# Feed-forward blocks of a two-layer encoder: 18 of 22 tile pairs as seven half-size products, output products in four groups between the pairs

## The chip, the cores and the metric

The kernel runs on one core of a Trainium2 chip. The metric is the device time of one launch in microseconds; lower is better. The engines are TensorE (PE, with its weight loads listed apart as PEld), VectorE (DVE), ScalarE (ACT), GpSimd (POOL) and SyncE (SP), which here only starts transfers.

## What is computed

One step of a two-layer encoder on 544 tokens (512 of a prompt and 32 of a sample, side by side), with 1024 features per token, in float32. Each layer has a feed-forward block, a token-mixing part, a cross attention and a second feed-forward block, each followed by a layer norm. The change is in the feed-forward blocks, of which there are four in a launch (`f1` and `f2` of layers 0 and 1):

```python
D_MODEL = 1024
D_FF = 2816
def swiglu(x, w_in, w_out):
    gate, up = jnp.split(x @ w_in, 2, axis=-1)
    return (jax.nn.silu(gate) * up) @ w_out
def trunk_layer(x, ...):
    x = layer_norm(ALPHA * x + 0.5 * swiglu(x, lw['w_ffn1_in'], lw['w_ffn1_out']), g[0], b[0])
    ...
    x = layer_norm(ALPHA * x + 0.5 * swiglu(x, lw['w_ffn2_in'], lw['w_ffn2_out']), g[3], b[3])
```

## The kernel before

**Layout.** Features lie on the 128 partitions and tokens in the free dimension: x is 8 feature tiles of 128 x 544, the hidden layer of a feed-forward block is 22 tiles (`FC`) of 128 x 544. The 544 tokens are two halves of 272 (`TH`). A matmul is always 128 x 128 weights against 128 x 272 values, into one of the eight PSUM banks; the banks are used in four pairs, one bank for each half. `bank_free[b]` counts how often pair b has been read out, and `freed(...)` is a wait for such a count.

**Precision by three products.** Weights and values are split into a high part (`WH`, `XH`, `HH`) and the rest (`WL`, `XL`, `HL`). Every product is hi x hi, hi x lo and lo x hi: three matmuls for each weight tile and half.

**Weights.** They come from HBM as chunks of eight 128 x 128 tiles (128 x 1024, 512 KB) into five slots (`WR`). SP refills a slot as soon as TensorE has done with it (`w_used`). For each chunk ScalarE writes the high part (`WH<-WR`), then GpSimd writes the low part over the raw chunk (`WL<-WR,WH`, line 374). Both are counted by `hi_ready` and `lo_ready`, for which TensorE waits.

**A feed-forward block.** `ffn_in` takes 44 chunks: a gate chunk and an up chunk for each of the 22 hidden tiles, 48 matmuls each (8 weight tiles, 2 halves, 3 products). The first four chunks (`quad`) run together, as the features come out of the layer norm. The gate goes to one PSUM pair and the up part to the next. ScalarE takes silu of the gate pair, VectorE (`gated`) multiplies it with the up pair and splits the result into `HH` and `HL`. `ffn_out` then takes 22 chunks of output weights: 8 output tiles of 22 weight tiles each, one after the other. VectorE adds each output tile to the residual `Y` (`residual`, line 1563) and gathers sums for the layer norm, which begins before the last output tile is done (`SPLIT`, `second_half`).

**Order.** There is no scheduler. Each engine runs its own list in the order in which it is written, and waits on semaphores; an engine never takes a later instruction ahead of one that waits.

Of the kernel before, what the change touches and what calls it, by code (L numbers as in the profile page):

```python
# [20 lines left out]
F32 = mybir.dt.float32  # L21
# [7 lines left out]
KC = D // 128  # L29
# [5 lines left out]
L = 2  # L35
# [34 lines left out]
USES = [{"f1i": 21, "f1o": 4, "win": 5, "memk": 2, "memv": 2, "wo": 3, "cq": 1, "co": 3, "f2i": 21, "f2o": 4},  # L70
        {"f1i": 21, "f1o": 3, "win": 4, "memk": 2, "memv": 2, "wo": 3, "cq": 1, "co": 2, "f2i": 21, "f2o": 3},
        {"f1i": 1, "win": 1, "cg": 4, "memk": 2, "cq": 1, "f2i": 1}, {"f1i": 1, "win": 1, "cg": 4, "memk": 2, "cq": 5, "co": 1, "f2i": 1}]
# [4 lines left out]
SPLIT = [(7,), (6, 7), (6, 7), (7,)]  # L77
# [10 lines left out]
ENDS = [("f1o", m, 22 * m + 21) for m in range(7)]  # L88
# [4 lines left out]
ENDS += [("f2o", m, 22 * m + 21) for m in range(7)]  # L93
INSIDE = [(n, m) for n, m, t in ENDS if t % 8 != 7]
ENDS = {(n, m): t for n, m, t in ENDS}

# [13 lines left out]
NAME = ("f1o", "wo", "co", "f2o")  # L110


CO_PAIR = (3, 0, 1, 0, 1, 0, 1, 0)


def build(nc, io):
    with ExitStack() as ctx:
# [44 lines left out]
        HH = place("HH", FC * T, F32R)  # L162
        HL = place("HL", FC * T, F32R)
        end = at[0]
        assert end <= nc.sbuf_top
# [96 lines left out]
        def ch(c, h):  # L262
# [8 lines left out]
        names = ("const_in small_in x_in0 x_in1 x_in2 x_in3 x_hi x_ready x_done mem_in mem_hi mem_ready mem_st "  # L271
                 "group_end h_ready y_upd y_sq q_add sums_ok sums_hi stats_ready half_mm y_last sq_last st_s st_q st_rd var rstd ln_d y_fin "
                 "hist_in caches_in gla_in pooled pool_mm pool_hi pool_lo kr_ready krp_ok krot_mm "
                 "rq_sq rq_mm rq_v rq_r ck_in latr_hi lat_ready tanh_r gq_ok z_in z_mm z_abs z_l B_ok eb_ok kdE kd_sub kd_ok "
                 "kdt_mm kdt_ok ds_mm ds_rd sb_ok lv_e lv_x lv_E lv_mm lv_sel o_mm o_ok o_sq o_ms o_v o_r o_y o_hi o_lo "
                 "v_mm v_a v_d qh_mm qh_ok q_mm k_mm qk_ok gv_mm vt_ok sc_mm mx_ok exp_ok p_ok pt_mm pt_a pt_d pv_mm pv_hi pv_lo "
                 "ta_ok pl_mm pl_rd tb_ok ml_mm ml_rd smp_mm smp_sel tc_ok m_ok mx_hi mx_lo "
# [28 lines left out]
        def pair(name, m):  # L306

            if name != "co":
                return m % 2, m // 2
            return CO_PAIR[m], CO_PAIR[:m].count(CO_PAIR[m])  # L310

# [8 lines left out]
        def qk_read(l, kind, i):  # L320

            return S["qk_ok"], l * len(QK) + QK.index((kind, i)) + 1

# [41 lines left out]
        @block.gpsimd  # L365
        def _(pool):

            for s in range(FIRST, SLOTS):
                pool.wait_ge(hi_ready[s], 1)
                pool.tensor_tensor(WL[s][:, :], WR[s][:, :], WH[s][:, :].bitcast(F32), ALU.subtract).then_inc(lo_ready[s], 1)  # L370
            with pool.Fori(1, L * ROUNDS) as q:
                for s in range(SLOTS):
                    pool.wait_ge(hi_ready[s], q + 1)
                    pool.tensor_tensor(WL[s][:, :], WR[s][:, :], WH[s][:, :].bitcast(F32),  # L374
                                       ALU.subtract).then_inc(lo_ready[s], 1)
# [3 lines left out]
        def _(pe):  # L379
# [129 lines left out]
            def ffn_in(l, name, n, between=None):  # L509
                quad(l, name, n, XH, XL, between)  # L510
                settle(pe)
                with pe.Fori(0, 4) as q:
                    for u in range(5):
                        for e in (0, 1):
                            j = CBASE[name] + 4 + 2 * u + e
                            pe.wait_ge(bank_free[e], l * UL[e] + UBASE[e][name] + q * 5 + u + 2)
                            s = j % SLOTS
                            n_ = l * ROUNDS + j // SLOTS + 2 * q
                            pe.wait_ge(hi_ready[s], n_ + 1)
                            tiles = chunk_tiles(2 * e, XH, XL)  # L520
                            for i, outs, first, last in tiles:
                                w = WH[s][:, i * 128:(i + 1) * 128]
                                for out, xh, xl in outs:
                                    mm(out, w, xh, first, False)
                                for out, xh, xl in outs:
                                    mm(out, w, xl, False, False)
                            pe.wait_ge(lo_ready[s], n_ + 1)
                            for i, outs, first, last in tiles:
                                w = WL[s][:, i * 128:(i + 1) * 128]
                                for out, xh, xl in outs:  # L530
                                    m = mm(out, w, xh, False, last)
                            m.then_inc(w_used[s], 1)

# [32 lines left out]
            n_of = {"f1o": 0, "wo": 1, "co": 2, "f2o": 3}  # L566

            def ffn_out(l, name, n, f):
# [1797 lines left out]
```

## Time and profile before

| what | value |
| --- | --- |
| time, median of 3 runs | 2875.93 us (2875.4 to 2876.94) |
| span of the profiled execution, first to last instruction | 2872.9 us |
| what lies around it, against the median | 3.0 us |
| TensorE busy | 2841.5 us, 99%, 22522 matmuls |
| VectorE busy | 1069.4 us, 37% |
| ScalarE busy | 940.7 us, 33% |
| GpSimd busy | 1080.6 us, 38% |

The profile comes from an execution of its own, whose total was not recorded apart from its span; it is put here as its span and the 3.0 us that separate the span from the median. Matmuls overlap in the trace, so the time of one is read from the distance between two starts and not from its listed duration. In rows of the trace the first number is the start in microseconds from the span's start and the second the time taken, in microseconds; a row with x2 or more covers several instructions.

### The profile page before, as it was taken

Reading aid. Unit: us, or ns where it says so; the run is one execution under the profiler, and the core shown is the slowest. Engines: PE = TensorE matmul, PEld = TensorE weight load, DVE = VectorE, ACT = ScalarE, POOL = GpSimd, SP = SyncE. Lnnn points to the kernel's source line nnn. Section 1 sums busy time; section 2 is a strip of 40 time slices with the busy share of each in tenths; the row PEclk is TensorE's granted clock in tenths of the full one; section 3 lists DMA queues with packets and bytes.
Section 4 is the critical chain, followed back from the end, with each engine's and each line's share of the span. In section 5 each row is a group of like instructions: output and inputs, shape, how many; then the busy total and the mean of one; then the engine's idle time right before and its main releaser. Section 6 shows DMA issues by size and latency. Waiting matters only on the chain.

```text
span 2872.9 us, 53835 instructions
## 1 busy us (share of the span) xinstructions
PE 2841.5 (99%) x22522; PEld 2751.0 (96%) x22522; DVE 1069.4 (37%) x1910; ACT 940.7 (33%) x1428; POOL 1080.6 (38%) x451
## 2 busy tenths in 40 slices
PE   8999999999999999999999999999999999999997
PEld 8999999799999899999999999987999998999997
DVE  3111255655436451112341111566555364511113
ACT  3222244522335352222342222444223353522223
POOL 3433324134372233334343333331343723333431
PEclk9999999999999999999999999999999999999999
DMA  4222222122362122222222222221223521222222
GB/s 159 86 87 88 89 67 93 45 89 90 96 206 74 52 81 88 85 84 87 88 85 87 88 88 89 84 84 39 87 90 103 198 67 58 82 84 86 87 89 69
DMA packets 75705, 257.08 MB, mean 89 GB/s; under 512 B 10704, under 2 KB 15696, under 8 KB 74256
## 3 DMA queue, kind: packets, MB, share of 16 engines
q1 hardware_dynamic: 68432, 240.66, 26.5%
q10 hardware_dynamic: 7104, 13.94, 1.3%
q8 instruction: 133, 2.18, 0.3%
q14 instruction: 36, 0.29, 0.0%
HBM read 246.70 MB, written 7.87 MB: 89 GB/s over the span
## 4 chain that ended last, share of the span: by engine, by line
PE 92%; DVE 3%; DVEq 2%; issue 1%; ACT 1%; DMA 0%; ACTq 0%; PEldq 0%
PE PS L384 91%; DVEq L1640 1%; DVE Y L1560 1%; PE PS L737 1%; ACT LNT L1099 0%; DVE O L1563 0%; DVE XL L1560 0%; PE PS L1036 0%; DVE LNT L1563 0%; DVEq L1890 0%; DVE LNT L1601 0%; DVEq L2098 0%; DVE P L1898 0%; DVE LNT L1610 0%; DMA WR<-in_w 0%
## 5 line engine op out<-in xcount | busy, mean ns | idle before, releaser
L374 POOL TENSOR_TENSOR WL<-WR,WH 128x1024 fp32r<-128x1024 f32 x445 | 1075.4, 2424 | 1736.0 <-ACT WH L1099 1735.8
L384 PE MATMUL PS<-XH,WH 128*128 128x272 f32 x4192 | 924.8, 291 | 11.8 <-DVE XL L1560 11.1
L384 PE MATMUL PS<-XL,WH 128*128 128x272 f32 x4192 | 916.0, 288 | 0.0
L384 PEld LDWEIGHTS PS<-XH,WH 128*128 128x128 f32 x4192 | 678.2, 188 | 21.4 <-issue 9.4
L1099 ACT ACTIVATE WH<-WR 128x1024 fp32r<-128x1024 f32 x450 | 473.9, 1056 | 678.4 <-DMA WR<-in_w 668.4
L384 PEld LDWEIGHTS PS<-XL,WH 128*128 128x128 f32 x4192 | 679.1, 189 | 0.8 <-issue 0.5
L384 PE MATMUL PS<-XH,WL 128*128 128x272 f32 x4192 | 643.4, 288 | 0.0
L384 PEld LDWEIGHTS PS<-XH,WL 128*128 128x128 f32 x4192 | 571.9, 188 | 0.0
L1560 DVE TENSOR_TENSOR LNT<-LNT,PS 128x544 f32<-128x544 f32 x88 | 63.5, 721 | 783.0 <-PE PS L384 749.6
L1099 ACT ACTIVATE LNT<-PS 128x544 f32<-128x544 f32 (+4 forms) x174 | 102.3, 598 | 718.7 <-PE PS L384 703.3
L384 PE MATMUL PS<-HL,WH 128*128 128x272 f32 x1408 | 299.0, 289 | 0.0
L384 PE MATMUL PS<-HH,WH 128*128 128x272 f32 x1408 | 298.0, 288 | 0.0
L384 PEld LDWEIGHTS PS<-HH,WH 128*128 128x128 f32 x1408 | 225.9, 189 | 0.2
L384 PEld LDWEIGHTS PS<-HL,WH 128*128 128x128 f32 x1408 | 224.6, 188 | 0.2
L1563 DVE SCALAR_TENSOR_TENSOR Y<-PS,Y 128x544 f32<-128x544 f32 (+1 forms) x76 | 47.8, 634 | 422.4 <-PE PS L384 422.2
L384 PE MATMUL PS<-HH,WL 128*128 128x272 f32 x1408 | 197.2, 288 | 0.0
L384 PEld LDWEIGHTS PS<-HH,WL 128*128 128x128 f32 x1408 | 184.5, 188 | 0.0
L1560 DVE TENSOR_TENSOR Y<-Y,LNT 128x272 f32<-128x272 f32 x256 | 118.4, 499 | 15.8 <-ACT LNT L1099 3.7
L1099 ACT ACTIVATE LNT<-LNT 128x272 f32<-128x272 f32 (+3 forms) x64 | 36.6, 572 | 173.7 <-DVEq L1991 106.2
L1560 DVE TENSOR_TENSOR LNT<-LNT 128x544 f32<-128x544 f32 (+3 forms) x76 | 79.6, 1047 | 27.9 <-ACT LNT L1099 25.7
L1099 ACT ACTIVATE Y<-Y,SMALL 128x272 f32<-128x272 f32 x128 | 77.0, 602 | 4.0 <-DVE Y L1560 3.7
L1099 ACT ACTIVATE XH<-Y,SMALL 128x272 fp32r<-128x272 f32 x112 | 68.6, 612 | 26.4 <-DVE Y L1560 18.6
(246 smaller groups left out, 2902.2 us busy)
## 6 DMA issues: line engine op xcount, KB each, us to landing
WR<-in_w SPq DMA_DIRECT2D x450, 512.0 KB, 3.5
MRAW<-in_mem ACTq DMA_DIRECT2D x2, 1024.0 KB, 4.8
MKs<-in_memk_in ACTq DMA_DIRECT2D x2, 1024.0 KB, 7.2
MVs<-in_memv_in ACTq DMA_DIRECT2D x2, 1024.0 KB, 11.1
out_mem_k<-MKp ACTq DMA_DIRECT2D x2, 1024.0 KB, 6.7
out_mem_v<-MVp ACTq DMA_DIRECT2D x2, 1024.0 KB, 9.0
out_y<-Y SPq DMA_DIRECT2D x3, 544.0 KB, 3.0
Y<-in_x ACTq DMA_DIRECT2D x2, 544.0 KB, 6.6
```

The lines of the kernel that those rows point to most:

```text
L374: pool.tensor_tensor(WL[s][:, :], WR[s][:, :], WH[s][:, :].bitcast(F32), ALU.subtract).then_inc(lo_ready[s], 1)
L384: return pe.matmul(out, lhsT, rhs, start=start, stop=stop, skip_group_check=True)
L737: pe.transpose(PS[:, 3 * e + bank, o + (i - kb) * 128:o + (i - kb + 1) * 128], p[:, po:po + 128], IDENT)
L1099: return act.activation(out, in_, func, **kw)
L1560: return ve.tensor_tensor(out, a, b, op)
L1563: return ve.scalar_tensor_tensor(out, a, sc, b, op0, op1)
L1640: ve.drain()
```

## The change

Per feed-forward block, the first 4 of the 22 pairs of hidden tiles (`PLAIN`) are computed as before. For each of the other 18 pairs, the weights form a 2 x 2 block matrix (gate and up by the two halves of the 1024 features), and x another (the two feature halves by the two token halves). The four output blocks are formed from seven block products (Strassen's scheme in its form with shared sums) and not from eight: `seven` issues them, `product` is one of them with 4 weight tiles, 3 matmuls each. The sums of x blocks (`TR`, split into `TX` and `TL`) are formed once per feed-forward block (`features`), the sums of weight blocks (`SR`, split into `SH` and `SL`, and one written over the up chunk itself) once per pair (`sums`, `up_lo`, `sums_lo`), all on VectorE. The seven results are put together in PSUM, by two copies of ScalarE (`PA`, `PB`) and by adds of VectorE. The low part of an up chunk moves from GpSimd to VectorE.

The output products are cut along the hidden tiles into four groups of 4, 5, 5 and 8 tiles (`KS`). The chunks of the first three are issued one by one between the pairs, in PSUM pairs 2 and 3 (`out_chunk`), and each partial output tile is added to `Y` by one more VectorE instruction; the last group (8 chunks) follows the last pair like a projection. `ORDER` says what follows what: pairs 4 to 8 with the 4 chunks of group 0 behind the first four of them; pairs 9 to 13 each with a chunk of group 1; pairs 14 to 18 each with a chunk of group 2; pairs 19, 20 and 21 with none. The layer norm's `SPLIT` is now (6, 7) at all four places. The loops of the feed-forward blocks are written out.

```diff
+PLAIN = 4
+KS = (4, 5, 5, 8)
+H0 = (0, 4, 9, 14)
+ORDER = []
+for _g, _ks in enumerate((range(4, 9), range(9, 14), range(14, 22))):
+    for _c, _i in enumerate(_ks):
+        ORDER.append(("in", _i, 0))
+        if _c < KS[_g]:
+            ORDER.append(("out", _g, _c))
...
 GpSimd
+                for j in range(FIRST if l == 0 else 0, CHUNKS):
+                    if j + 1 in gates_of_pairs:
+                        continue
+                    s, n = chunk_at(l, j)
+                    if j in gates_of_pairs:
+                        pool.wait_ge(*weights_summed(l, *gates_of_pairs[j], 2))
+                    pool.wait_ge(hi_ready[s], n + 1)
                     pool.tensor_tensor(WL[s][:, :], WR[s][:, :], WH[s][:, :].bitcast(F32),
                                        ALU.subtract).then_inc(lo_ready[s], 1)
...
 TensorE
+            def product(l, bank, hi, lo, o, xh, xl, k0, width, x0, first, last, then=None):
...
+                pe.wait_ge(hi_sem, hi_n)
+                for k in range(4):
+                    w = wh[:, o + k * 128:o + (k + 1) * 128]
+                    mm(out, w, xh[:, xs[k]], first and k == 0, False)
+                    mm(out, w, xl[:, xs[k]], False, False)
+                pe.wait_ge(lo_sem, lo_n)
+                for k in range(4):
+                    m = mm(out, wl[:, o + k * 128:o + (k + 1) * 128], xh[:, xs[k]], False, last and k == 3)
...
+                pe.wait_ge(*freed(l, 1, name, use))
+                product(l, 2, up_hi, up_lo, 0, TX, TL, 0, TH, 0, True, True, S["ff_mm"])
+                product(l, 3, sum_hi, sum_lo, 0, TX, TL, 4, TH, 0, True, True, S["ff_mm"])
+                pe.wait_ge(*freed(l, 0, name, use))
+                product(l, 0, gate_hi, gate_lo, 0, XH, XL, 0, T, 0, True, True, S["ff_mm"])
+                product(l, 1, sum_hi, sum_lo, 512, TX, TL, 8, TH, 0, True, True, S["ff_mm"])
+                pe.wait_ge(*part_formed(l, name, i, "r"))
+                product(l, 2, sum_hi, sum_lo, 1024, XH, XL, 4, T, TH, False, True, S["ff_mm"])
+                product(l, 3, up_hi, up_lo, 512, TX, TL, 12, TH, 0, False, True, w_used[su])
+                pe.wait_ge(*copied(l, name, i, "p1"))
+                product(l, 0, gate_hi, gate_lo, 512, XH, XL, 4, T, 0, False, True, w_used[sg])
...
+                for m in range(m0, m1 + 1):
+                    b = 2 + m % 2
+                    ps = [p for p in range(c * 8, c * 8 + 8) if p // K == m]
+                    if ps[0] % K == 0:
+                        pe.wait_ge(*freed(l, b, name, 2 + 4 * g + m // 2))
+                    tiles = [(p % 8, halves(2 * b, HH, HL, (H0[g] + p % K) % HN), p % K == 0, p % K == K - 1) for p in ps]
+                    part(l, j, tiles, w_used[j % SLOTS] if m == m1 else S["group_end"])
...
 ScalarE, for each pair i
+                        act.wait_ge(*product_done(l, name, i, "p5"))
+                        f(PB, PS[:, 2, 0:TH], ACT.Copy).then_inc(S["ff_copy"], 1)
+                        act.wait_ge(*product_done(l, name, i, "p1"))
+                        f(PA, PS[:, 0, 0:TH], ACT.Copy).then_inc(S["ff_copy"], 1)
+                        if i + 1 < FC:
+                            gate_hi(i + 1)
+                            up_hi(i + 1)
+                            sums_hi_(i + 1)
...
+                        f(LNT[2][:, 0:TH], PS[:, 0, 0:TH], ACT.Silu).then_inc(bank_free[0], 1)
+                        act.wait_ge(*freed(l, 1, name, use + 1))
+                        f(LNT[2][:, TH:T], C12, ACT.Silu).then_inc(S["ff_copy"], 1)
+                        act.wait_ge(*part_formed(l, name, i, "h"))
+                        f(HH[:, hidden(i)], LNT[3], ACT.Copy).then_inc(S["ff_copy"], 1)
+                        if i + 1 < FC:
+                            out_hi(i + 1)
...
 VectorE, sums of the weights of pair i
+                        if i > PLAIN:
+                            ve.wait_ge(*product_done(l, name, i - 1, "p3"))
+                        settle(ve)
+                        tt(SR[:, 0:512], a11, a21, ALU.subtract)
+                        ve.drain()
+                        tt(a21, a21, a22, ALU.add).then_inc(S["ff_sum"], 1)
+                        ve.drain()
+                        tt(SR[:, 512:1024], a21, a11, ALU.subtract)
+                        ve.drain()
+                        tt(SR[:, 1024:1536], a12, SR[:, 512:1024], ALU.subtract).then_inc(S["ff_sum"], 1)
...
+                    plain(0)
+                    plain(1)
+                    features()
+                    sums(PLAIN)
+                    plain(2)
+                    up_lo(PLAIN)
+                    sums_lo(PLAIN)
+                    plain(3)
+                    for kind, a, c in ORDER:
+                        if kind == "out":
+                            for m in range(KC):
+                                if ((m + 1) * KS[a] - 1) // 8 == c:
+                                    ve.wait_ge(*group_end(l, name + "o" + str(a), m))
+                                    settle(ve)
+                                    y = Yf[:, m * T:(m + 1) * T]
+                                    stt(two(y), banks2(4 + 2 * (m % 2)), 0.5 / ALPHA, two(y), ALU.mult,
+                                        ALU.add).then_inc(bank_free[2 + m % 2], 1)
+                            continue
...
```

On TensorE, the second chunk of output group 1, which stands behind pair 10, reads as follows in the changed program. `WH_60` and `WL_59` are its chunk; `HH` and `HL` are hidden tiles; `bank_free2` and `bank_free3` are waits for PSUM pairs 2 and 3. The first rows end output tile 1, the middle ones are the whole of output tile 2, the last ones the first weight tile of output tile 3; rows that differ only in repeating are left out:

```order
L489 MATMUL PS<-HH,WH_60 128x272 [waits w_hi2]
...
L489 MATMUL PS<-HH,WL_59 128x272 [waits w_lo2]
L489 MATMUL PS<-HH,WL_59 128x272 x3
L489 MATMUL PS<-HH,WH_60 128x272 [waits w_hi2,bank_free2]
...
L489 MATMUL PS<-HH,WL_59 128x272 [waits w_lo2]
L489 MATMUL PS<-HH,WL_59 128x272 x9
L489 MATMUL PS<-HH,WH_60 128x272 [waits w_hi2,bank_free3]
L489 MATMUL PS<-HH,WH_60 128x272
L489 MATMUL PS<-HL,WH_60 128x272 x2
...
L489 MATMUL PS<-TX,WH_63 128x272 [waits w_hi3,bank_free1]
```

Output tiles 1 and 3 both lie in PSUM pair 3, and both have matmuls in this one chunk; before, output tiles took turns on pairs 0 and 1 with 22 weight tiles to each.

On VectorE, the stretch from the same chunk's predecessor to the chunk itself reads as follows in the changed program (`WR_61` and `WR_64` are the up and gate chunk of the next pair):

```order
L1741 TENSOR_TENSOR LNT<-LNT,PS 128x272 [waits ff_copy,ff_mm] x2
L1741 TENSOR_TENSOR SR<-WR_64,WR_61 128x512 [waits ff_mm,w_landed3,w_landed4]
L1741 TENSOR_TENSOR WR_61<-WR_61 128x512
L1741 TENSOR_TENSOR SR<-WR_61,WR_64 128x512
L1741 TENSOR_TENSOR SR<-WR_64,SR 128x512
L1741 TENSOR_TENSOR LNT<-LNT,PS 128x544 [waits w_used0]
L1741 TENSOR_TENSOR WL_62<-WR_61,WH_63 128x1024 [waits w_hi3]
L1741 TENSOR_TENSOR SL<-SR,SH 128x1536 [waits ff_hi]
L1741 TENSOR_TENSOR LNT<-LNT 128x272
L1741 TENSOR_TENSOR LNT<-LNT 128x544 [waits bank_free0,ff_copy]
L1741 TENSOR_TENSOR HL<-LNT,HH 128x544 [waits ff_copy]
L1744 SCALAR_TENSOR_TENSOR Y<-PS,Y 128x544 [waits group_end] x2
```

In the program before, one hidden tile has these rows on VectorE:

```order
L1560 TENSOR_TENSOR LNT<-LNT,PS 128x544 [waits bank_free0,w_used2]
...
L1679 COPY HH<-LNT 128x544
...
L1560 TENSOR_TENSOR HL<-LNT,HH 128x544
```

The work of a pair on VectorE goes from three instructions to eleven, and the additions of finished output tiles to `Y` (the last row) stand behind all of them.

## Rows read from the trace of the kernel before

**Rows 1.** The page: the span, and busy time of each engine.
```profile
span 2872.9 us, 53835 instructions
PE 2841.5 (99%) x22522; PEld 2751.0 (96%) x22522; DVE 1069.4 (37%) x1910; ACT 940.7 (33%) x1428; POOL 1080.6 (38%) x451
```

**Rows 2.** Busy time by engine in a stretch inside `ffn_in`: length, busy (instructions), clock, DMA.
```profile
2520.00:2560.00 40.00, 40.00 (x320) 40.00 (x319) 5.67 (x9) 8.50 (x11) 14.37 (x6) 1.00 0.25 80
```

**Rows 3.** Timeline, TensorE: matmuls of two halves by turns, then of one half alone.
```profile
105.70 0.41 PE L384 MATMUL PS<-XH,WH 128*128 128x272 f32 x2
105.95 0.42 PE L384 MATMUL PS<-XL,WH 128*128 128x272 f32 x2
...
2842.80 0.29 PE L384 MATMUL PS<-HH,WH 128*128 128x272 f32 x1
2842.93 0.28 PE L384 MATMUL PS<-HL,WH 128*128 128x272 f32 x1
```

**Rows 4.** Groups by form, VectorE: busy us, mean ns of one, idle before.
```profile
L1560 DVE TENSOR_TENSOR LNT<-LNT,PS 128x544 f32<-128x544 f32 x88 | 63.5, 721 | 783.0 <-PE PS L384 749.6 <-ACT LNT L1099 33.4
L1560 DVE TENSOR_TENSOR HL<-LNT,HH 128x544 f32 x80 | 58.1, 726 | 11.7 <-issue 0.3
L1560 DVE TENSOR_TENSOR LNT<-LNT 128x272 f32<-128x272 f32 x16 | 7.1, 442 | 1.2
L1560 DVE TENSOR_TENSOR WL<-WR,WH 128x1024 fp32r<-128x1024 f32 x3 | 3.6, 1222 | 0.7 <-ACT WH L1099 0.7
```

**Rows 5.** Groups by form, ScalarE and GpSimd.
```profile
L1099 ACT ACTIVATE WH<-WR 128x1024 fp32r<-128x1024 f32 x450 | 473.9, 1056 | 678.4 <-DMA WR<-in_w 668.4 <-issue 7.5 <-DVE MVp L2117 2.2
L1099 ACT ACTIVATE LNT<-Y 128x544 f32<-128x544 f32 x52 | 34.0, 654 | 74.8 <-DVEq L1575 74.7
L1099 ACT ACTIVATE MMH<-MRAW 128x2048 fp32r<-128x2048 f32 x2 | 3.8, 1901 | 0.0
L374 POOL TENSOR_TENSOR WL<-WR,WH 128x1024 fp32r<-128x1024 f32 x445 | 1075.4, 2424 | 1736.0 <-ACT WH L1099 1735.8
```

**Rows 6.** Timeline, VectorE and GpSimd side by side, token mixing.
```profile
686.76 0.72 DVE L1563 SCALAR_TENSOR_TENSOR MT<-LNT,PS 128x544 f32<-128x544 f32 x1 [2.23 <-PE PS L384]
687.57 2.16 DVE L1560 TENSOR_TENSOR MIX<-LNT,MT 128x544 f32<-128x544 f32 x1
...
686.77 2.38 POOL L374 TENSOR_TENSOR WL<-WR,WH 128x1024 fp32r<-128x1024 f32 x1 [0.63 <-ACT WH L1099]
```

**Rows 7.** Timeline, VectorE, one hidden tile of `ffn_in`.
```profile
106.07 0.72 DVE L1560 TENSOR_TENSOR LNT<-LNT,PS 128x544 f32<-128x544 f32 x1 [9.87 <-PE PS L384]
106.99 0.45 DVE L1679 CAST HH<-LNT 128x544 f32 x1 [0.20 <-issue]
107.59 0.72 DVE L1560 TENSOR_TENSOR HL<-LNT,HH 128x544 f32 x1 [0.15 <-issue]
```

**Rows 8.** Timeline, VectorE and ScalarE, start of a feed-forward block.
```profile
1053.67 0.72 DVE L1560 TENSOR_TENSOR LNT<-LNT,PS 128x544 f32<-128x544 f32 x1 [2.73 <-ACT LNT L1099]
...
1056.62 1.06 ACT L1099 ACTIVATE WH<-WR 128x1024 fp32r<-128x1024 f32 x1 [3.17 <-DMA WR<-in_w]
```

**Rows 9.** Busy time by engine behind the last matmuls; the clock stands before the DMA share.
```profile
2858.00:2859.00 1.00, 0.72 (x4) 0.29 (x2) 0.93 (x4) 0.70 (x2) 0.00 (x0) 1.00 0.00 0
2861.00:2862.00 1.00, 0.00 (x0) 0.00 (x0) 0.89 (x2) 0.27 (x1) 0.00 (x0) 0.73 0.17 57
2862.00:2863.00 1.00, 0.00 (x0) 0.00 (x0) 0.74 (x2) 0.50 (x2) 0.00 (x0) 0.50 0.00 0
```

**Rows 10.** Timeline, TensorE, the first matmuls of the kernel.
```profile
7.40 0.57 PE L384 MATMUL PS<-XH,WH 128*128 128x272 f32 x1 [7.40 <-DVE XL L1560]
8.00 0.43 PE L384 MATMUL PS<-XH,WH 128*128 128x272 f32 x1
8.22 0.43 PE L384 MATMUL PS<-XL,WH 128*128 128x272 f32 x1
...
11.75 0.29 PE L384 MATMUL PS<-XH,WH 128*128 128x272 f32 x1
```

More of the change, by code:

```diff
@@ L159, in build @@
         W0 = at[0]
[L162 to L165, printed above, removed]
+        HH = place("HH", HN * T, F32R)
+        HL = place("HL", HN * T, F32R)
+        TLO = at[0]
+        TR = place("TR", 16 * TH)
+        TL = nc.alloc_sbuf_tensor_at("TL", [128, 16 * TH], F32R, offset=TLO)
+        TX = place("TX", 16 * TH, F32R)
+        SLO = at[0]
+        SR = place("SR", 3 * 512)
+        SL = nc.alloc_sbuf_tensor_at("SL", [128, 3 * 512], F32R, offset=SLO)
+        SH = place("SH", 3 * 512, F32R)
+        end = W0 + 2 * FC * T * 4
+        assert at[0] <= end <= nc.sbuf_top
+        PA, PB, RSUM, UA = (LN_[:, i * TH:(i + 1) * TH] for i in range(4))
+        C12, C22 = LN_[:, 4 * T:4 * T + TH], LN_[:, 4 * T + 2 * TH:4 * T + 3 * TH]
+        CPAIR = LN_[:, 4 * T:4 * T + 2 * TH]
+        CUP = LN_[:, 4 * T + TH:4 * T + 3 * TH]
         at[0] = W0
@@ L507, in quad @@
                             one(i, 1, c, w_used[(j0 + i) % SLOTS] if c == KC - 1 else None)
[L509 to L532, printed above, removed]
             def norm_sums(n):
@@ new lines, in _ @@
+            n_of = {"f1": 0, "wo": 1, "co": 2, "f2": 3}
+            def product(l, bank, hi, lo, o, xh, xl, k0, width, x0, first, last, then=None):
+                (wh, hi_sem, hi_n), (wl, lo_sem, lo_n) = hi, lo
+                out = PS[:, bank, 0:TH]
+                xs = [slice((k0 + k) * width + x0, (k0 + k) * width + x0 + TH) for k in range(4)]
+                pe.wait_ge(hi_sem, hi_n)
[6 more added lines that the diff above has]
+                    m = mm(out, wl[:, o + k * 128:o + (k + 1) * 128], xh[:, xs[k]], False, last and k == 3)
+                if then is not None:
+                    m.then_inc(then, 1)
@@ L588, in proj_rest, with proj_end @@
+            def proj_end(l, name, n, parts, bank):
+                for m, (j, tiles) in zip((6, 7), parts):
+                    pe.wait_ge(*bank(m))
+                    part(l, j, of(0, tiles), S["half_mm"])
+                norm_sums(n)
+                second_half(l, n_of[name], parts)
             def proj_rest(l, name, n, H, Lo, start):
@@ L2288, in layout @@
     for n, wi, wo in (("f1", "w_ffn1_in", "w_ffn1_out"), ("f2", "w_ffn2_in", "w_ffn2_out")):
-        w[n + "i"] = groups(a[wi]).reshape(L, 2, FC, 128, -1).transpose(0, 2, 1, 3, 4).reshape(L, 2 * FC, 128, -1)
-        w[n + "o"] = packed(tiles_of(a[wo]).transpose(0, 1, 3, 2, 4))
+        gu = groups(a[wi])
+        out = tiles_of(a[wo]).transpose(0, 1, 3, 2, 4)
+        parts = [packed(out[:, :, H0[g]:H0[g] + KS[g]]) for g in range(3)]
+        chunks = [gu[:, p % 2 * FC + p // 2] for p in range(2 * PLAIN)]
+        for kind, i, c in ORDER:
+            chunks += [gu[:, FC + i], gu[:, i]] if kind == "in" else [parts[i][:, c]]
+        last = packed(np.stack([out[:, m, H0[3] + k] for m, k in TAIL_ORDER], 1))
+        w[n] = np.concatenate([np.stack(chunks, 1), last], 1)
     cuts = np.cumsum([0, 256, 256, 256, 32, 128, 128, 256, 16, 256, 3072])
```

370 lines of the change are left out of this document (251 added, 119 removed).

## Prediction

> **What bounds the kernel now.** I read the page first: TensorE is busy for 99% of the span, the other engines for less than 40% [rows 1]. Then a stretch inside `ffn_in`: 320 matmuls in 40.0 us with no gap at the full clock, while VectorE works 5.7 us, ScalarE 8.5 and GpSimd 14.4 [rows 2]. The price of a matmul is 125 to 126 ns (40.0 / 320 = 125.0, where one or two records may be missing; start to start 0.25 us for two [rows 3]). I use 125.7. It is the same where consecutive matmuls fill one bank only (2842.80 to 2842.93) as where they alternate [rows 3], so half-size products lose nothing there. A feed-forward block is 44 + 22 chunks of 48 matmuls, 398 us, and four of them are 55% of the time. The kernel is bound by the count of matmuls as long as nobody is late. So the question is what the change takes off TensorE, and who becomes late.
>
> **What is removed.** A pair costs 7 products x 12 = 84 matmuls where it cost 96. 12 x 125.7 ns = 1.51 us a pair, 18 pairs in each of four blocks: 864 matmuls, **108.6 us less**. Output products keep their 1056 matmuls a block. The page "TensorE: Matmul & The Clock Gate" of the Trainium skill, section "Back-to-back issue gap", gives N/2.4 + 2.5 ns for one matmul, 116 ns here, by which the saving would be 100 us. The rows have 125.7.
>
> **What is added on VectorE, and the chain it makes.** Time zero is the first matmul of a pair; each product takes 1.51 us, so the seven end at 1.51, 3.0, 4.5, 6.0, 7.55, 9.05 and 10.55. The weight sums of the next pair wait for the fifth product. From there VectorE has one list without slack, priced by width: 0.44 us for 272 columns, 0.73 for 544, 1.22 for 1024 with two SBUF inputs, 0.72 for 544 with one from PSUM [rows 4], so about 1.04 ns a column: 0.69 for 512 and 1.75 for 1536. A step that needs the one before adds 0.2 us, and a result of TensorE is picked up 0.37 us after the next chunk's first matmul started (105.70, 106.07) [rows 3, 7].
> The four dependent sums: 7.9 to 11.3. The add that frees PSUM pair 1: to 12.05. Now comes a lock: where GpSimd's 2.38 us instruction started at 686.77, VectorE's two-SBUF-input instruction issued at 687.57 took 2.16 us and ended 0.58 us after GpSimd, while the one with a PSUM operand kept its 0.72 [rows 6]. Alone, this form takes 0.73 [rows 4]. GpSimd starts the gate chunk's low part when the four sums are done (11.35) and needs 2.42 [rows 5], to 13.8. `up_lo` waits behind it and ends at 14.9, `sums_lo` at 16.6, the 272-wide add at 17.05, the product with silu at 18.0, ScalarE's high part (0.65 [rows 5]) at 18.7, `HL` at 19.5. Only then do the additions of output tiles to `Y` come: the first ends at about 20.25.
> The page "VectorE: DVE Perf Modes" of the Trainium skill (the errata table on SBUF-source operations) gives 58 cycles beside the columns, 0.34 us for 272 columns. By it the chain would be 0.9 us shorter and the sum below some 26 us smaller, about 2909. The row has 0.44, and the row decides.
>
> **Term 1: pairs behind pairs.** Between pairs 8 and 9, 19 and 20, 20 and 21 no output chunk stands. TensorE is at the next pair at 10.55, and gets PSUM pair 1 at 12.1 (1.55 late). After 8 matmuls (13.1) it needs the low part of the up chunk, there at 14.95 (1.85 late); the second product needs `SL` at 16.45, there at 16.65 (0.2). Together 3.6 us, and nothing of it comes back, since the next list is again counted from the fifth product. 12 such places: **+43 us**. Without the lock it is 1.8 each (22 us); I take the price with it, because rows 6 show just this pair of instructions. Elsewhere an output chunk (6.03 us) stands between, TensorE arrives at 16.6, and all of this is hidden.
>
> **Term 2: an output chunk that needs its own bank again.** In groups 1 and 2 (5 weight tiles to an output tile) the second chunk ends output tile 1 and begins output tile 3, and the fourth ends 4 and begins 6; each time the two share a PSUM pair. TensorE must wait for VectorE's addition of the first, and VectorE comes to it only behind the whole list of the pair. TensorE wants to go on at 10.55 + 7 x 0.754 = 15.85 in the second chunk and at 10.55 + 6 x 0.754 = 15.1 in the fourth, and gets the bank at 20.3: 4.45 and 5.2 us. Group 0 has whole output tiles in each chunk and is spared. 9.65 us a group, eight groups: **+77 us**. Without the lock 1.75 less at each place (49 in all).
>
> **Term 3: the start of a block.** Behind the first four chunks TensorE has four more of 6.03 us, 24.1 us of cover. In that time VectorE has two hidden tiles (to 4.5; in the trace the first starts right at 1053.67 [rows 8]), four sums of 1088 columns (5.5), two low parts of 2176 (4.8), four weight sums (3.4), a hidden tile (2.2), `up_lo` (1.2), `sums_lo` (1.75): to 23.4 if alone. GpSimd's low parts of three plain chunks and of the first gate chunk, 2.42 each, lock it out for 9.7 more: 33. The weights themselves come 3.1 us behind the release (1053.5 to 1056.62 [rows 8]) and are not last. `SL` is needed at 26.6, so TensorE is 6.3 late, and 0.7 later again because VectorE finishes another hidden tile before the first `RSUM`. 7 us, four times: **+28 us**. If VectorE and GpSimd interleaved perfectly it would be 0; if every instruction met the other, 40.
>
> **Term 4: the clock.** Behind the last matmul (about 2858.7) the granted clock stayed at 1.00 and fell to 0.50 within 2861 to 2862, some 2.75 us later [rows 9]. The waits of term 2 are longer than that. What a cold TensorE costs is seen at the start: matmuls 227 ns apart from 7.40 to 11.2, about 16 of them, then 125 [rows 10]: 16 x 0.1 = 1.65 us (there the granted clock reads 1.00, so the spacing is the witness). With a fall at 12 of the 16 waits, **+20 us**; 0 if none, 26 if all, and twice that if coming back takes longer.
>
> **Hidden.** ScalarE gains two 272-wide copies, one high part of 1536 (between 1.06 for 1024 and 1.90 for 2048 [rows 5]) and the high part of the hidden tile a pair: some 6 us in 10.6. It is ready before VectorE at every step above. The transfers are the same 66 chunks. `SPLIT` (6, 7) leaves 48 instead of 66 matmuls behind the first half of the layer norm; I put it at nothing, 3 us either way.
>
> **Sum.** Against the profiled execution (2872.9 span and 3.0 around it, 2875.9, equal to the median): 2875.9 - 108.6 + 43 + 77 + 28 + 20 = **2935 us**, 2.1% slower.
>
> **The rivals.**
> The clock holds: terms 1 to 3 stand, 2915. For it: the waits are only 2 us longer than the fall took, and the one fall shown is at the end of the kernel. 25%.
> The clock costs more: it falls in every long wait, comes back at twice the price, and falls at some of the shorter ones too: 2960 to 2980. 14%.
> The waits inside the output chunks do not appear, which is the rival on the other side: 2935 - 77 - 20 = 2838, faster. It decides at one point: VectorE's first addition to `Y` of that chunk would have to end by 15.1 and not at 20.3. Against it: both lists are in fixed order and `bank_free3` stands in front of output tile 3. 8%.
> GpSimd does not hold VectorE up here: the lock leaves all terms; term 1 becomes 22, term 2 becomes 49, term 3 near 0, clock 15: 2853, slightly faster. Rows 6 speak against it. 6%.
> The terms cancel to within 0.2% (which is also about what a measurement of this kernel tells from no change): 3%.
> My case, 2922 to 2950: 44%.
>
> **How the numbers follow.** Slower holds 44 + 25 + 14 and part of the smaller misjudgements, 0.84; faster 0.13; same 0.03. The likeliest case's time is 2935. The range from 2893 to 2972 takes in the clock's two ends and a third of term 2 or 3 gone wrong.
>
> **What would show it.** Step by step, in the profile after: 21658 matmuls at 125 to 126 ns; TensorE's share down to about 94%; in each feed-forward block four gaps of 4 to 5 us in front of a matmul on `HH` released by VectorE's addition to `Y`; three pairs of gaps of 1.5 to 2 us in front of a `TX` product; a late start of the first pair by 6 to 7 us; GpSimd's instruction beside a VectorE instruction on `WL` that takes over 2.4 us. The clock below 1.00 in slices with the long gaps. The prediction is wrong if output chunks run through in 6 us, if `WL` on VectorE takes 1.2 us beside GpSimd, or if other waits fill the pairs with an output chunk behind them, which I take as 16.6 us without a gap.

## The result and the profile after

| | before | after |
| --- | --- | --- |
| median | 2875.66 us (2875.26 to 2876.94, 4 runs) | 2937.43 us (2934.64 to 2938.16, 4 runs) |
| ratio, 95% interval | 1 | 1.0213 (1.0199 to 1.0228) |
| span of the profiled execution | 2872.9 us | 2936.3 us |
| mean granted clock of that execution | 0.998 | 0.980 |

The changed kernel is 2.1% slower, where 2935 us was forecast. The page after, its span, its busy times (to set beside [rows 1]), and the chain that ended last:

```profile
span 2936.3 us, 53539 instructions
PE 2797.9 (95%) x21690; PEld 2693.4 (92%) x21690; DVE 1787.3 (61%) x2674; ACT 1155.7 (39%) x1800; POOL 930.0 (32%) x379
PE 78%; DVE 10%; DVEq 7%; ACT 3%; issue 2%; ACTq 0%; DMA 0%; POOL 0%; PEldq 0%
```

TensorE has fewer matmuls, and yet a longer span: it no longer works without a break. VectorE, busy for 61% only, stands on the chain for 10%. A low share of busy time did not keep it from being the engine that TensorE waits for. The view of waits names two of its results (in total, times, longest), all of them in the feed-forward blocks:

```profile
PE PS L489 <- DVE Y L1744: 66.9, 16, 4.9
PE PS L489 <- DVE WL L1741: 22.0, 16, 1.7
```

One of the 16 long waits, on the three engines. This is group 1 of the first block, its second output chunk, the place of the order rows ahead. The pair before it started at 161.98. TensorE:

```profile
161.98 0.28 PE L489 MATMUL PS<-TX,WH 128*128 128x272 f32 x1
...
172.52 0.41 PE L489 MATMUL PS<-HH,WH 128*128 128x272 f32 x2
...
173.52 0.66 PE L489 MATMUL PS<-HH,WL 128*128 128x272 f32 x4
...
176.65 1.29 PE L489 MATMUL PS<-HH,WL 128*128 128x272 f32 x9
181.71 0.82 PE L489 MATMUL PS<-HH,WH 128*128 128x272 f32 x2 [3.76 <-DVE Y L1744]
...
183.23 0.43 PE L489 MATMUL PS<-TX,WH 128*128 128x272 f32 x1
183.46 0.43 PE L489 MATMUL PS<-TL,WH 128*128 128x272 f32 x1
...
187.09 0.37 PE L489 MATMUL PS<-TL,SH 128*128 128x272 f32 x1
187.30 0.29 PE L489 MATMUL PS<-TX,SH 128*128 128x272 f32 x1
187.42 0.29 PE L489 MATMUL PS<-TL,SH 128*128 128x272 f32 x1
```

VectorE and GpSimd at the same place:

```profile
169.93 0.69 DVE L1741 TENSOR_TENSOR SR<-WR,WR 128x512 f32<-128x512 f32 x1 [1.18 <-PE PS L489]
...
172.24 0.69 DVE L1741 TENSOR_TENSOR SR<-WR,SR 128x512 f32<-128x512 f32 x1
172.85 0.71 DVE L1741 TENSOR_TENSOR LNT<-LNT,PS 128x544 f32<-128x544 f32 x1
173.66 2.84 DVE L1741 TENSOR_TENSOR WL<-WR,WH 128x1024 fp32r<-128x1024 f32 x1
176.42 1.75 DVE L1741 TENSOR_TENSOR SL<-SR,SH 128x1536 fp32r<-128x1536 f32 x1
178.09 0.43 DVE L1741 TENSOR_TENSOR LNT<-LNT 128x272 f32<-128x272 f32 x1
178.73 0.72 DVE L1741 TENSOR_TENSOR LNT<-LNT 128x544 f32<-128x544 f32 x1 [0.21 <-issue]
180.29 0.72 DVE L1741 TENSOR_TENSOR HL<-LNT,HH 128x544 fp32r<-128x544 f32 x1 [0.83 <-ACT HH L1247]
180.94 1.35 DVE L1744 SCALAR_TENSOR_TENSOR Y<-PS,Y 128x544 f32<-128x544 f32 x2
...
173.01 2.41 POOL L479 TENSOR_TENSOR WL<-WR,WH 128x1024 fp32r<-128x1024 f32 x1 [5.99 <-DVE SR L1741]
```

Three things are to be seen. Output tile 1 has its last 12 matmuls from 172.52 on, the last four of them at 173.52, and is complete at about 174.2; VectorE comes to its addition to `Y` only at 180.94, behind a list that began at 169.93. TensorE covers the first part of that time with output tile 2 and stands from about 177.8 on. In that list `WL` takes 2.84 us where it takes 1.22 alone [rows 4], beside GpSimd's 2.41. And behind the wait TensorE's matmuls stand 0.227 us apart (183.23, 183.46) and not 0.125, until 187.30. The view of busy time by stretches says the same with the granted clock (the number ahead of the DMA share): full before the wait, half behind it, full again.

```profile
160.00:177.60 17.60, 17.60 (x143) 17.60 (x142) 12.27 (x14) 6.39 (x9) 4.81 (x2) 1.00 0.31 93
177.60:181.70 4.10, 0.35 (x3) 0.13 (x2) 3.05 (x6) 1.60 (x2) 0.53 (x1) 0.85 0.00 0
181.70:187.30 5.60, 5.59 (x25) 5.60 (x25) 0.58 (x1) 0.40 (x1) 1.83 (x1) 0.50 0.33 94
187.30:197.00 9.70, 9.70 (x79) 9.70 (x79) 4.56 (x8) 3.38 (x4) 0.92 (x1) 1.00 0.15 45
```

To find where the 63.4 us between the spans come from, I sorted the distances between the starts of consecutive matmuls, in both traces. The sizes of gaps and waits are such distances, from start to start; in the sums each is counted less the 0.126 us of an ordinary distance. A matmul counts as slow where the next starts 0.205 to 0.245 us later.

| in the trace after | measured | forecast |
| --- | --- | --- |
| 864 matmuls fewer (18338 of the 272-wide distances instead of 19202), ordinary distance 0.1255 us | -108.6 | -108.6 |
| term 1: 12 places, a gap of 1.23 us (1.58 at two of them) and one of 1.92 | +35.5 | +43 |
| term 2: 16 waits, 4.04 us in the second chunk and 4.80 in the fourth (4.40 and 5.17 once each) | +69.5 | +77 |
| term 3: 4 block starts, two main gaps, of 0.7 to 1.2 and of 2.36 us | +12 | +28 |
| term 4: slow matmuls, 531 instead of 91, 0.1 us each | +45 | +20 |
| 32 more short matmuls in the layer norms, 0.22 us each | +7 | 0 |
| small distances and gaps up to 0.5 us, spread over the kernel, the remainder | +3 | 0 |
| sum | +63 | +59 |

The total was right by luck in part: three terms came out 31 us too large together, and the clock with what had been put at nothing 35 us too small. The 32 short matmuls are why the page has 21690 matmuls and not the 21658 of the forecast. `SPLIT` changed for the layer norms behind the four feed-forward blocks; each of these has 8 more of its 272-wide sums at the end, and that stretch takes 4.7 us where it took 2.8.

### The profile page after: what moved, and what is told of

The parts are those of the page before. It is cut to its first block, busy times and chain, and to the rows that moved or that the text cites. A ratio compares the mean times of both kernels' runs of the same rounds, so it can differ in the third digit from the quotient of the medians.

```text
span 2936.3 us, 53539 instructions
## 1 busy us (share of the span) xinstructions
PE 2797.9 (95%) x21690; PEld 2693.4 (92%) x21690; DVE 1787.3 (61%) x2674; ACT 1155.7 (39%) x1800; POOL 930.0 (32%) x379
## 4 chain that ended last, share of the span: by engine, by line
PE 78%; DVE 10%; DVEq 7%; ACT 3%; issue 2%; ACTq 0%; DMA 0%; POOL 0%; PEldq 0%
PE PS L489 77%; DVEq L1962 2%; DVE WL L1741 1%; ACT WH L1247 1%; DVEq L1821 1%; DVE SR L1741 1%; DVE LNT L1741 1%; DVE Y L1741 1%; DVE TR L1741 1%; DVEq L1915 1%; DVE WR L1741 1%; DVEq L1871 1%; PE PS L887 1%; ACT LNT L1247 1%; DVE Y L1744 0%
## 5 line engine op out<-in xcount | busy, mean ns | idle before, releaser
L479 POOL TENSOR_TENSOR WL<-WR,WH 128x1024 fp32r<-128x1024 f32 x375 | 929.8, 2489 | 1965.2 <-ACT WH L1247 1364.8
L489 PE MATMUL PS<-XH,WH 128*128 128x272 f32 x2464 | 600.6, 293 | 9.4 <-DVE XL L1741 8.6
L489 PE MATMUL PS<-XL,WH 128*128 128x272 f32 x2464 | 590.5, 289 | 0.0
L489 PEld LDWEIGHTS PS<-XH,WH 128*128 128x128 f32 x2464 | 427.2, 189 | 18.3 <-issue 9.3
L489 PEld LDWEIGHTS PS<-XL,WH 128*128 128x128 f32 x2464 | 428.2, 190 | 0.8 <-issue 0.5
L489 PE MATMUL PS<-XH,WL 128*128 128x272 f32 x2464 | 427.3, 289 | 0.0
L489 PEld LDWEIGHTS PS<-XH,WL 128*128 128x128 f32 x2464 | 356.1, 189 | 0.0
L1741 DVE TENSOR_TENSOR WL<-WR,WH 128x1024 fp32r<-128x1024 f32 x75 | 201.8, 2692 | 7.3 <-ACT WH L1247 0.7
L489 PE MATMUL PS<-TX,WH 128*128 128x272 f32 x576 | 160.6, 304 | 12.0 <-DVE LNT L1741 12.0
L489 PE MATMUL PS<-TL,WH 128*128 128x272 f32 x576 | 159.9, 303 | 0.0
```

Of the source, the lines that this page charges most:

```text
L489: return pe.matmul(out, lhsT, rhs, start=start, stop=stop, skip_group_check=True)
L1741: return ve.tensor_tensor(out, a, b, op)
```

## The experiments

All kernels were timed against the kernel before (2875.3 to 2875.6 us). Ratios are to it.

**1. The addition to `Y` moved ahead, nothing else.** Where an output tile's bank is used again in the same chunk, VectorE adds it before `up_lo` and `sums_lo`. (`reused` says whether it is such a tile, `add` is the addition as it was, and the later loop leaves these tiles out.)

```diff
...
+                        if AFTER[a] is not None and AFTER[a][0] == "out":
+                            _, g_, c_ = AFTER[a]
+                            for m in range(KC):
+                                if ((m + 1) * KS[g_] - 1) // 8 == c_ and reused(g_, m):
+                                    add(g_, m)
                         if a + 1 < FC:
                             up_lo(a + 1)
                             sums_lo(a + 1)
```

> In the changed kernel (2937.4 us) TensorE stands 3.9 and 4.7 us in front of an output tile that needs a PSUM pair again in the same chunk, 16 times, 69 us in all, and after each of these waits its matmuls come 227 ns apart for a while, some 30 us more. Here VectorE adds the one finished output tile concerned to Y right behind the add that frees PSUM pair 1, at about 12.4 us from the pair's start, and not behind the whole list of the pair; nothing else is moved. My theory (order on VectorE, and a clock that falls in the wait): both go, 2838 us, plus or minus 6. Rival 1 (the slow matmuls have nothing to do with these waits): 2868. Rival 2 (VectorE is simply too busy, and the wait moves to the next step of the chain): above 2900, with new gaps in front of TX products.

Measured: 2838.18 us, ratio 0.9869 (0.9853 to 0.9885): 99 us less than the changed kernel, and faster than before. The same place in its trace, VectorE and then TensorE:

```profile
172.16 0.72 DVE L1744 SCALAR_TENSOR_TENSOR Y<-PS,Y 128x544 f32<-128x544 f32 x1 [0.76 <-PE PS L489]
172.97 1.36 DVE L1741 TENSOR_TENSOR WL<-WR,WH 128x1024 fp32r<-128x1024 f32 x1
...
174.35 1.42 PE L489 MATMUL PS<-HH,WL 128*128 128x272 f32 x10
175.61 0.42 PE L489 MATMUL PS<-HH,WH 128*128 128x272 f32 x2
```

TensorE runs through. All 16 waits are gone, and slow matmuls fall from 531 to 274, with no run of them in an output chunk. Terms 1 and 3 keep their gaps (48 us in sum, as before the edit). So the order on VectorE alone makes the waits, and their whole price, with the clock, is 99 us. Terms 2 and 4 were forecast at 97 together, but as 77 and 20, where the parts are 70 and 30 (experiment 2): the near agreement is again in part luck. The addition waits 0.76 us for TensorE now, and GpSimd is nearly done in that time, so `WL` takes 1.36.

**2. The waits filled, not removed.** TensorE runs 28 or 34 extra matmuls, whose results nobody uses, into a free bank while it waits.

```diff
+                    if m >= 2 and (m - 1) * K // 8 == c and ps[0] % K == 0 and ((m - 1) * K - 1) // 8 == c:
+                        pe.wait_ge(*freed(l, 1, name, 2 + (H0[g] + (K if g == 1 else K) + c) - PLAIN + 1))
+                        s_ = j % SLOTS
+                        for k in range(28 if c == 1 else 34):
+                            mm(PS[:, 2, 0:TH], WH[s_][:, 0:128], HH[:, H0[g] % HN * T:H0[g] % HN * T + TH], True, True)
```

> All waits stay, but in the 16 long ones TensorE issues 28 or 34 matmuls on a tile of the chunk, into a PSUM bank whose next use starts afresh, which fill 3.5 and 4.3 of the 3.9 and 4.7 us. Theory (the clock falls because TensorE stands still, and costs about 30 us behind these 16 waits): 2907 us, plus or minus 6, and no matmuls 227 ns apart behind them. Rival (the slow matmuls come from something else, for example from VectorE and GpSimd being late): 2937 or more.

Measured: 2908.21 us, ratio 1.0109 (1.009 to 1.0128), 29 us less than the changed kernel, though its output products wait as long as there. (Its runs spread over 12 us, 2901 to 2913, and the granted clock with them, 0.995 to 0.990.) Slow matmuls: 279, none of their runs behind the 16 places. TensorE at this place:

```profile
175.79 3.69 PE L489 MATMUL PS<-HH,WH 128*128 128x272 f32 x28
179.72 0.52 PE L489 MATMUL PS<-HH,WH 128*128 128x272 f32 x2 [0.23 <-DVE Y L1749]
...
180.58 0.29 PE L489 MATMUL PS<-TX,WH 128*128 128x272 f32 x1
180.70 0.29 PE L489 MATMUL PS<-TL,WH 128*128 128x272 f32 x1
```

Matmuls behind it are 0.12 us apart. That separates the wait from the clock: some 29 us of the 99 are the clock, 70 the waiting.

**3. GpSimd's gate part later.** It waits until VectorE has done both low parts.

```diff
-                        pool.wait_ge(*weights_summed(l, *gates_of_pairs[j], 2))
+                        pool.wait_ge(*sums_low(l, *gates_of_pairs[j]))
```

> GpSimd forms the low part of a pair's gate chunk only when VectorE has written the low part of the sums, and not beside up_lo. Theory (the two engines lock each other out for instructions with two SBUF inputs): VectorE's WL takes 1.2 us and not 2.7, its chain is 1.7 us shorter, the 16 long waits become 2.2 and 3.0 us (28 us), the gaps between pairs behind pairs shrink from 2.9 to about 2.4 us, with fewer falls of the clock: 2880 to 2900 us. Rival (the long VectorE instruction is slow by itself, or GpSimd's later low part makes TensorE wait as much at the first gate product): 2930 to 2945.

Measured: 2932.11 us, ratio 1.0195 (1.0178 to 1.0212). I had expected 2880 to 2900, and that was wrong. The rows say why:

```profile
170.53 1.23 DVE L1741 TENSOR_TENSOR WL<-WR,WH 128x1024 fp32r<-128x1024 f32 x1
...
173.99 2.59 DVE L1741 TENSOR_TENSOR LNT<-LNT 128x544 f32<-128x544 f32 x1 [0.22 <-issue]
...
173.50 2.49 POOL L479 TENSOR_TENSOR WL<-WR,WH 128x1024 fp32r<-128x1024 f32 x1 [9.34 <-DVE SL L1741]
```

`WL` on VectorE took 1.23 us, as the lock's removal would have it, but GpSimd's instruction now met the product with silu, which took 2.59 instead of 0.72. The lock had only moved down the list, and the addition to `Y` came no earlier: the waits grew to 4.29 and 5.03 us. That the kernel is 5 us faster all the same goes with fewer slow matmuls, 454 and not 531.

**4. The same, but out of the whole list.** Where an output chunk stands between, GpSimd waits until VectorE has written `HL` of the pair before.

```diff
+                        n_, i_ = gates_of_pairs[j]
+                        if i_ > PLAIN and AFTER[i_ - 1][0] == "out":
+                            pool.wait_ge(S["h_ready"], (2 * l + (n_ == "f2")) * FC + i_)
```

> The test of the lock that the second run did not make, because there GpSimd's instruction only moved from beside up_lo to beside the product with silu. Here, for pairs with an output chunk in front of them, it waits until VectorE has written HL of the pair before, so that it meets no VectorE instruction with two SBUF inputs in the chain; TensorE needs it only 3 us later. Nothing else is changed. Theory (the lock costs 1.6 us once a pair, wherever it falls): the 16 long waits become 2.3 and 3.1 us, 26 us less, and with fewer falls of the clock 2890 to 2908 us. Rival (no lock in this chain): 2932 to 2940 as before.

Measured: 2899.08 us, ratio 1.008 (1.0063 to 1.0096). Both instructions are fast now, and GpSimd starts behind them:

```profile
170.60 1.23 DVE L1745 TENSOR_TENSOR WL<-WR,WH 128x1024 fp32r<-128x1024 f32 x1
...
174.06 0.72 DVE L1745 TENSOR_TENSOR LNT<-LNT 128x544 f32<-128x544 f32 x1 [0.21 <-issue]
...
176.42 4.72 POOL L483 TENSOR_TENSOR WL<-WR,WH 128x1024 fp32r<-128x1024 f32 x2 [11.81 <-DVE HL L1745]
```

The waits shrink to 2.42 and 3.18 us, by 1.62 each, which is what `WL` got faster by (2.84 to 1.23). So the lock is real and its price is 1.6 us a place. Of these shorter waits 13 of 16 are still followed by slow matmuls (436 in all).

**5. Both removed.** The early addition, and GpSimd as in experiment 3.

> The first two together. Theory: the 16 waits are gone already by the early addition, so the shorter chain only helps where a pair follows a pair (12 places, 2.9 to about 2.4 us, and some falls of the clock there): 2825 to 2838 us. Rival (the lock costs at more places than the chain shows, since it also slows the rest of VectorE's list): below 2820. Other rival (the later gate low part is now last at the first gate product): 2840 or more.

Measured: 2827.28 us, ratio 0.983 (0.9813 to 0.9846). Here no run of slow matmuls stands behind any wait of a feed-forward block, though 47 us of gaps are left in them: each pair without an output chunk in front is held up in pieces of 0.5 to 1.6 us with some matmuls between, where it was 1.23 (or 1.58) and 1.92. With the early addition alone there were 48 us of such gaps and 274 slow matmuls in the kernel, here there are 170. So nearly all of the 11 us between the two kernels is the clock, and not a shorter wait.

**6. The weight sums in pieces.** Each sum waits for the last product that reads what it overwrites (`p7`, `p6` and `p3`, the second, fourth and fifth in the order of issue), not all for the latest. For that the first two sums also move ahead in VectorE's list, in front of the adds that follow the fourth product.

```diff
-                            ve.wait_ge(*product_done(l, name, i - 1, "p3"))
+                                ve.wait_ge(*product_done(l, name, i - 1, "p7"))
...
+                        if part == 1:
+                            ve.wait_ge(*product_done(l, name, i - 1, "p6"))
+                            settle(ve)
                         tt(SR[:, 512:1024], a21, a11, ALU.subtract)
...
                         tt(RSUM, PB, PS[:, 3, 0:TH], ALU.add).then_inc(S["ff_part"], 1)
+                        if a + 1 < FC:
+                            sums(a + 1, 0)
```

> The changed kernel with one edit: the four weight sums of the next pair no longer all wait for the fifth product. The first waits for the second product, the third for the fourth product, and only the last for the fifth, each for the reader of the piece that it overwrites. Additions to Y stay behind the whole list. Theory (VectorE's chain from the fifth product on sets both kinds of wait): the sums end at about 8.8 us from the pair's start and not 11.3, the whole chain is 2.6 us shorter, the 16 long waits shrink from 3.9 and 4.7 to 1.3 and 2.1 us (42 us less), too short for the clock to fall (30 us less), and where a pair follows a pair 2.9 becomes about 0.8 (25 us less, and some falls): 2835 us, plus or minus 12. Rival (the chain is set by when the weights land or by TensorE's last products): above 2900.

Measured: 2844.86 us, ratio 0.9895 (0.9878 to 0.9911), 93 us less than the changed kernel. The whole list moves ahead: the 16 waits are 1.67 us (once 2.01) and 2.42 us (once 2.78), 31.5 us in all, the first gap of term 1 is gone and the second is 0.78 or 1.3 (9.9 us in all). Runs of slow matmuls stand behind 6 of the 8 longer waits and behind none of the shorter; I had expected none at all.

**7. Early addition and sums in pieces, and with the later GpSimd.**

> The early addition of the first experiment together with the early sums. Theory: against the early addition alone (2838 us) only the 12 places where a pair follows a pair change, 2.9 to about 0.8 us each, and the falls of the clock there go: 2800 to 2808 us. If the early sums help only through the long waits, this is 2838.

> The early addition, the early sums, and the gate's low part behind the low part of the sums. With the sums early, GpSimd then works from about 13 to 15.4 us, and TensorE needs it at 14.6 where a pair follows a pair: 0.8 us again, in another place. Theory: the same as the early addition with the early sums, 2798 to 2808 us. Rival (the gate's place is worth 11 us as it was without the early sums): about 2793.

Measured: 2800.78 us, ratio 0.9743 (0.9727 to 0.9759) for the two; 2807.73 us, 0.9766 (0.9749 to 0.9782) with all three. The third edit, worth 11 us on top of the early addition alone, costs 7 us here: there are 16 gaps of up to 1.1 us in front of the gate chunk's low part, which GpSimd now delivers late, and 16 of up to 1.5 us in front of the fifth product, which waits for VectorE's `RSUM` (the two kinds 30 us together). The kernel with two edits was timed again beside the next one:

> The same kernel as the early addition with the early sums, beside the one with quarters on the same chip: 2800.8 us again, within 2 us.

Measured: 2800.98 us, ratio 0.9741 (0.9727 to 0.9754).

**8. GpSimd's instruction in quarters**, on top of the two edits, so that VectorE gets its turn in between.

```diff
+                    for q_ in range(4 if j in gates_of_pairs else 1):
+                        x_ = slice(256 * q_, 256 * q_ + 256) if j in gates_of_pairs else slice(0, 1024)
+                        p_ = pool.tensor_tensor(WL[s][:, x_], WR[s][:, x_], WH[s][:, x_].bitcast(F32), ALU.subtract)
```

> The early addition and early sums (2800.8 us), with GpSimd's low part of a pair's gate chunk in four instructions of 256 columns instead of one of 1024, so that a VectorE instruction waits for a quarter at most. In the run without it up_lo was issued at 139.02 and held until GpSimd's end at 139.92, and TensorE waited 0.7 to 1.2 us for it at 12 places. Theory: 0.5 us less at each, and up to 1 us at the start of each block: 2788 to 2798 us. Rival (four short instructions cost GpSimd more than they free, or VectorE is then held by several of them in turn): 2800 or more.

Measured: 2795.61 us, ratio 0.9723 (0.9709 to 0.9736), 5.4 us less than the same without quarters and the fastest of all kernels, 2.8% below the kernel before. The groups of VectorE and GpSimd in it (busy time, mean ns of one):

```profile
L1743 DVE TENSOR_TENSOR WL<-WR,WH 128x1024 fp32r<-128x1024 f32 x75 | 111.7, 1491 | 7.3 <-ACT WH L1249 0.7
L1743 DVE TENSOR_TENSOR SL<-SR,SH 128x1536 fp32r<-128x1536 f32 x72 | 156.2, 2170 | 0.0
L481 POOL TENSOR_TENSOR WL<-WR,WH 128x256 fp32r<-128x256 f32 x288 | 289.6, 1035 | 425.5 <-DVE SR L1743 403.6 <-ACT WH L1249 21.9
```

Without quarters `WL` took 1886 ns on average and `SL` 1869. GpSimd pays for it, four quarters of 1.04 us instead of one instruction of 2.41 to 2.49, and has the time. The gain is only in part where I expected it. At the 12 places of term 1 the wait for `WL` shrinks (from 0.78 to 0.51 at eight of them), but a wait of 0.72 for `SL` appears, and together they are some 2.5 us longer. The four block starts are shorter, by 1.2 us each: the gap of 2.36 for `SL` has become two of about 0.7. The two profiled executions are 2.8 us apart (2798.23 and 2795.37 us); the rest of the 5.4 goes with the granted clock, which was 0.998 in all five runs with quarters and fell to 0.996 or 0.997 in three of the five without.

## Why the prediction was right, point by point

The mechanisms of all four terms were there. That the total came within 3 us is luck: terms 1 to 3 were 31 us too large, and the clock, with what had been put at nothing, was 35 us too small.

**What bounds it, what is removed.** Right. The distance of matmuls stayed at 125.5 ns and the products cost what their count says.

**The chain on VectorE.** Its order and its releasers were as worked out, and the early addition shows that this order alone makes term 2. Counted from 161.98, the sums began at 7.95 us (forecast 7.9), the add on PSUM pair 1 ended at 11.6 (12.05), `up_lo` at 14.5 (14.9), `HL` at 19.0 (19.5), and TensorE had its bank at 19.7 (20.3). Nearly all of the difference arose in the four dependent sums: 0.77 us from start to start, where I had added 0.2 us to 0.69 for the dependence. It takes 0.5 us off each of the 16 waits, 8 us in all, and that is why term 2 is 69.5 and not 77. Term 1 is smaller by the same: its first gap is 1.1 us beyond an ordinary distance instead of 1.55, and the third, for `SL` (0.2), did not come as a wait of its own. The second was right at 1.8. The prices by width held (0.69 for 512 columns, 1.75 for 1536). The 58 cycles that the prediction sets against them from the errata table of the Trainium skill's page "VectorE: DVE Perf Modes" are not that section's figure for such an instruction: below the table it gives (N + 151)/0.96 ns for a float32 `tensor_tensor`, which is 0.44 us for 272 columns, as in the row.

**The lock.** Right in kind and size at this place (14.5 for the end of `up_lo`). It belongs to the sum: experiment 4 takes 1.6 us off each wait by it. But my reading before experiment 3 that it could simply be moved away was wrong, as experiment 3 showed: GpSimd's 2.4 us meets something on VectorE wherever the list has no room.

**Term 3, the start of a block: over-sized, 12 and not 28.** TensorE's first matmul of the pair is at 58.23 in the first block; 24.1 us of cover counted back from there, the first four chunks end at 34.1. VectorE and GpSimd in that time:

```profile
36.74 4.69 DVE L1741 TENSOR_TENSOR TR<-Y 128x1088 f32<-128x1088 f32 x2
41.53 3.32 DVE L1741 TENSOR_TENSOR TR<-Y,TR 128x1088 f32<-128x1088 f32 x1
...
51.09 2.88 DVE L1741 TENSOR_TENSOR SR<-WR,WR 128x512 f32<-128x512 f32 x1
...
59.68 3.93 DVE L1741 TENSOR_TENSOR SL<-SR,SH 128x1536 fp32r<-128x1536 f32 x1
...
49.29 4.13 POOL L479 TENSOR_TENSOR WL<-WR,WH 128x1024 fp32r<-128x1024 f32 x1 [5.60 <-ACT WH L1247]
```

`SL` was ready at 63.6, 29.5 us behind and not 33. The lock was nearly right: four instructions of VectorE show it, one of the two in the first row (3.49 us, where the same form takes 1.29 alone), and those of 3.32, 2.88 and 3.93, each 2.0 to 2.2 us longer than alone, 8.6 together where 9.7 was forecast. The larger part of the error is the start: VectorE was through with its two hidden tiles 2.6 us behind the first four chunks and not 4.5, because the first was ready before they ended (it began at 32.52). The other steps were 0.6 cheaper in sum. With `SL` at 29.5 TensorE is 2.9 late instead of 6.3, and the further 0.7 for `RSUM` did not appear: 3.0 us a block.

**Term 4, the clock: under-sized, 45 and not 20.** The kind was right, as experiment 2 shows. Three parts of its sum were too small. The clock fell behind all 16 long waits, not 12. A fall cost 13 to 25 slow matmuls, 297 behind the 16 waits, 18.6 on average where I had taken 16 from the kernel's start (30 us and not 20). And it fell behind shorter ones that I had put at nothing: three of the four block starts and three of the twelve places of term 1, 92 slow matmuls or 9 us. The remaining 5 us of the slow distances are scattered. The rival in which the clock costs more was right that it falls in every long wait and at some of the shorter ones, and wrong that coming back costs twice as much (18.6 matmuls against 16). Its time of 2960 to 2980 was not reached, for that reason and because the other terms were smaller.

**The other rivals.** The rival on the other side, waits that do not appear, is what experiment 1 built. Its 2838 was the measured time to 0.2 us, which is luck too: it holds 71 us for terms 1 and 3 and none for the clock, and the trace of experiment 1 has 48 us of gaps, 18 us of slow matmuls and some 4 us of the rest. The rival without a lock is refuted by the 2.84 us row and by experiment 4. The rival in which the clock holds is refuted by 531 slow matmuls.

**A term put at nothing.** For `SPLIT` the prediction allowed 3 us either way. It cost about 7: the 32 short matmuls of the table, 8 at the end of each feed-forward block.

**Open.** Why the same double gap of term 1 is followed by slow matmuls at some places and not at others I did not find out. It is 3 of 12 places in the changed kernel and 5 of 12 in experiments 1, 2 and 4. It varies without any edit: the kernel with the early addition and the sums in pieces has a run of slow matmuls at one block start in one profiled execution and at none in the other. Some 3 us of the 63.4 are small distances that I have counted but not explained.

## What to carry to other kernels

When work is moved off the bounding engine, write down the list of the engine that takes it, in its fixed order, and ask at each place which later instruction somebody else waits for. Here an addition of 0.7 us, at the wrong place of the list 16 times, turned a gain of 1.3% into a loss of 2.1%. Let each instruction wait only for what it itself overwrites, and put it in the list where that wait ends: this alone was worth 93 us. An edit that pays beside one version may cost beside another (the later GpSimd: 11 us gained, then 7 lost), so it has to be tried in the combination that is kept. And check a sum term by term even when its total is right: here errors of 31 and 35 us hid each other.

## What the hardware showed that I had not expected

A long wait of TensorE is paid twice. All sizes here are distances between two starts. Behind gaps of 4.0 to 5.2 us the granted clock went to half each time (16 of 16), and the matmuls stood 0.227 us apart for 2.9 to 5.7 us. Behind gaps of 3.18 to 3.55 us they did so 8 of 8 times (experiment 4), behind gaps of 2.42 to 2.78 us 5 of 8 times (experiment 4) and 6 of 8 (experiment 6), and behind those of 1.67 to 2.01 us never (0 of 8, experiment 6). Behind 1.23 and 1.92 us with eight matmuls between it was 3 to 5 of 12 times. With the same sum of gaps in smaller pieces, at most 1.6 us, it never happened (experiment 5: 47 us of gaps, 170 slow matmuls, against 48 us and 274 in experiment 1). In these kernels, then, gaps cut in pieces cost less than the same time in longer ones.

Between GpSimd and VectorE the hold is for whole instructions: VectorE's instruction with two SBUF inputs took 2.84 us beside GpSimd's 2.41 and 1.23 alone, and the one with a PSUM input kept its 0.71 within it. It goes both ways: GpSimd's instruction that started at 49.29, inside one of VectorE's that ran to 51.2, took 4.13 us instead of 2.4. Four GpSimd instructions of a quarter let `WL` in earlier, at 1.49 on average instead of 1.89, and held `SL` up longer, 2.17 instead of 1.87.
